# The mLSTM heads' scores and weighted values as three one-pass products of rounded parts and remainders

## What was changed

Each head's queries, keys, values and weights are split as well. ScalarE rounds queries and keys (`query_key_hi`), values (`values_hi`) and weights (`weights_hi`); GpSimd makes the remainders of keys, queries and values (`head_split_lo`), VectorE those of the weights (`weights_lo`). TensorE then adds three one-pass products for each plain product, in the same places as before. The parts lie in regions of the arena that are not in use at the time, one for the first four heads and one for the last four; keys and values are laid out anew for that. GpSimd's multiplication of the gate is put between the splits of the last two heads. Context lines are cut, and one line that follows the new layout.

```diff
@@ -83,6 +83,15 @@
+        KT_AT, V_AT, O_AT, SPLIT = 12288, 16384, 20512, 2 * (2 * S + 2 * VW + 3 * S)
+        def split_inside_arena(name, at):
+            with nc.sbuf_tensor(f"below_{name}", [P, at], F32):
+                with nc.sbuf_tensor(name, [P, SPLIT], F32R) as tensor:
+                    return tensor
+        split_in = [split_inside_arena("split_in_o", O_AT), split_inside_arena("split_in_k_and_v", KT_AT + 2048)]
         arena = sb("arena", [P, 28704])
@@ -102,6 +111,7 @@
         rout_const = sb("rout_const", [P, 2, E])
+        q_hi = sb("q_hi", [P, 2, S], F32R)
         h_hi = sb("h_hi", [P, 2, P], F32R)
@@ -157,9 +167,20 @@
         qT = words(8192, 4096).rearrange("p (c t) -> p c t", c=KC)
-        kT = words(12288, 4096).rearrange("p (c t) -> p c t", c=KC)
-        v_ext = words(16384, NT * NH * VW).rearrange("p (t h d) -> p t h d", t=NT, h=NH)
-        o_sig = words(20512, 4096).rearrange("p (t d) -> p t d", t=NT)
+        kT_of = words(KT_AT, 4096).rearrange("p (c t) -> p c t", c=KC)
+        kT = [kT_of[:, (c + KC // 2) % KC, :] for c in range(KC)]
+        v_ext = words(V_AT, NT * NH * VW).rearrange("p (x t h d) -> p x t h d", x=2, t=NT, h=2)
+        o_sig = words(O_AT, 4096).rearrange("p (t d) -> p t d", t=NT)
+        def split_parts(region):
+            parts, at = [], 0
+            for n, width in ((2, S), (2, S), (2, VW), (2, VW), (1, 3 * S), (1, 3 * S)):
+                parts.append(region[:, at:at + n * width].rearrange("p (n w) -> p n w", n=n))
+                at += n * width
+            return parts
+        k_hi, k_lo, v_hi, v_lo, p_hi, p_lo = zip(*(split_parts(region) for region in split_in))
+        q_lo = [a[:, :, :].rearrange("p k s -> p (k s)") for a in (h_hi, h_lo)]
         x_in = qT.rearrange("p c t -> p (c t)").rearrange("p (t d) -> p t d", t=NT)
@@ -249,7 +270,9 @@
         s_exp = sem("exps_ready")
-        s_p = sem("weights_ready")
+        s_p = sem("weights_then_weights_lo_ready")
+        s_head_hi = sem("q_k_k_then_values_then_weights_hi_ready")
+        s_head_lo = sem("k_q_k_q_then_values_lo_ready")
         s_av = sem("heads_multiplied")
@@ -319,6 +342,7 @@
         GROUPS = [(0, 0), (1, 0), (2, 0), (0, 1), (1, 1), (2, 1), (3, 0), (3, 1)]
+        HEAD_HI = {"k": lambda i, dc: 5 * i + 2 + dc, "v": lambda i: 5 * i + 4, "p": lambda i: 5 * i + 5}
         HEADS = [(2 * half + n, b) for half in range(2) for b in range(2) for n in range(2)]
@@ -669,34 +693,38 @@
             def head_scores(i):
-                h, b = HEADS[i]
-                tok = slice(b * S, (b + 1) * S)
                 if i:
                     pe.wait_ge(s_cols, 1)
-                pe.wait_ge(s_free, BANK_CREDIT + (8 if i < 4 else 20))
+                pe.wait_ge(s_head_lo, 5 * i + 4)
+                hi, lo = k_hi[i // 4], k_lo[i // 4]
                 for j in range(2):
+                    keys = slice(j * P, (j + 1) * P)
                     for dc in range(2):
-                        ins = pe.matmul(ps[:, 4, j * S:(j + 1) * S],
-                                        kT[:, 2 * h + dc, b * S + j * P:b * S + (j + 1) * P],
-                                        qT[:, 2 * h + dc, tok], start=dc == 0, stop=dc == 1)
+                        ins = products(ps[:, 4, j * S:(j + 1) * S],
+                                       [(hi[:, dc, keys], q_hi[:, dc, :]), (hi[:, dc, keys], q_lo[dc]),
+                                        (lo[:, dc, keys], q_hi[:, dc, :])], dc == 0, dc == 1)
                 ins.then_inc(s_st, 1)
             def head_values(i):
-                h, b = HEADS[i]
-                p = probs[:, i % 2, :]
-                pe.wait_ge(s_p, i + 1)
-                pe.wait_ge(s_free, BANK_CREDIT + (12 if i < 4 else 24))
-
-                sums = [[(p[:, 0:128], 0)], [(p[:, 128:256], 0), (p[:, 256:384], 1)],
-                        [(p[:, 384:512], 0), (p[:, 512:640], 1)], [(p[:, 640:768], 1)]]
-                for n, terms in enumerate(sums):
-                    for m, (w, j) in enumerate(terms):
-                        ins = pe.matmul(ps[:, 4 + n, 0:HD + 1], w, v_ext[:, 2 * b + j, h, 0:HD + 1],
-                                        start=m == 0, stop=m == len(terms) - 1)
-                ins.then_inc(s_av, 1)
+                half = i // 4
+                sums = [[(0, 0)], [(128, 0), (256, 1)], [(384, 0), (512, 1)], [(640, 1)]]
+                def weighted(weights, values, first, last):
+                    for n, terms in enumerate(sums):
+                        for m, (at, j) in enumerate(terms):
+                            ins = pe.matmul(ps[:, 4 + n, 0:VW], weights[:, 0, at:at + P], values[:, j, :],
+                                            start=first and m == 0, stop=last and m == len(terms) - 1)
+                    return ins
+                pe.wait_ge(s_head_lo, 5 * i + 5)
+                pe.wait_ge(s_head_hi, HEAD_HI["p"](i))
+                weighted(p_hi[half], v_hi[half], True, False)
+                weighted(p_hi[half], v_lo[half], False, False)
+                pe.wait_ge(s_p, 2 * i + 2)
+                weighted(p_lo[half], v_hi[half], False, True).then_inc(s_av, 1)
@@ -1183,9 +1211,9 @@
                 elif part == 1:
-                    act.activation(kT[:, half * 4 + c, :], bank, ACT.Copy, scale=HD ** -0.5).then_inc(s_free, 1)
+                    act.activation(kT[half * 4 + c], bank, ACT.Copy, scale=HD ** -0.5).then_inc(s_free, 1)
                 elif part == 2:
-                    act.activation(v_ext[:, c, 2 * half:2 * half + 2, 0:HD],
+                    act.activation(v_ext[:, half, c, :, 0:HD],
                                    bank.rearrange("p (h d) -> p h d", h=2), ACT.Copy).then_inc(s_free, 1)
@@ -1193,6 +1221,31 @@
                 act.activation(exps[:, i % 2, :], exps[:, i % 2, :], ACT.Exp).then_inc(s_exp, 1)
+            def query_key_hi(i):
+                h, b = HEADS[i]
+                tok = slice(b * S, (b + 1) * S)
+                act.wait_ge(s_free, BANK_CREDIT + (8 if i < 4 else 20))
+                if i:
+                    act.wait_ge(s_st, i)
+                if i == 4:
+                    act.wait_ge(s_head_lo, 20)
+                act.activation(q_hi[:, :, :], qT[:, 2 * h:2 * h + 2, tok], ACT.Copy).then_inc(s_head_hi, 1)
+                for dc in range(2):
+                    act.activation(k_hi[i // 4][:, dc, :], kT[2 * h + dc][:, tok], ACT.Copy).then_inc(s_head_hi, 1)
+            def values_hi(i):
+                h, b = HEADS[i]
+                act.wait_ge(s_free, BANK_CREDIT + (12 if i < 4 else 24))
+                if i:
+                    act.wait_ge(s_av, i)
+                act.activation(v_hi[i // 4], v_ext[:, i // 4, 2 * b:2 * b + 2, h % 2, :], ACT.Copy).then_inc(s_head_hi, 1)
+            def weights_hi(i):
+                act.wait_ge(s_p, 2 * i + 1)
+                act.activation(p_hi[i // 4][:, 0, :], probs[:, i % 2, :], ACT.Copy).then_inc(s_head_hi, 1)
@@ -1220,9 +1273,16 @@
                         evacuate(u // 2, c)
-                    if step == 0 and i < 3:
-                        head_exp(i + 1)
+                    if step == 0:
+                        weights_hi(i)
+                        if i < 3:
+                            head_exp(i + 1)
+                    if step == 1:
+                        query_key_hi(i + 1)
+                    if step == 3 and i < 3:
+                        values_hi(i + 1)
                     if step == 5 and i == 3:
+                        values_hi(4)
                         head_exp(4)
@@ -1234,8 +1294,13 @@
                         evacuate(u // 2, c)
+                    if i < 4 and step == 0:
+                        weights_hi(4 + i)
                     if i < 3 and step == 0:
                         head_exp(5 + i)
+                        query_key_hi(5 + i)
+                    if i < 3 and step == 2:
+                        values_hi(5 + i)
                     if u == 15 and c in (1, 2):
@@ -1248,7 +1313,10 @@
                     act.activation(exp_neg_m[:, :, :, :], cols[:, 1], ACT.Exp, scale=-1.0).then_inc(s_em, 1)
+                if u == 5:
+                    query_key_hi(0)
                 if u == 6:
+                    values_hi(0)
                     head_exp(0)
@@ -1591,7 +1659,7 @@
                 if i >= 2:
-                    dve.wait_ge(s_p, i - 1)
+                    dve.wait_ge(s_p, 2 * i - 3)
                 else:
@@ -1611,11 +1679,17 @@
                 if i >= 2:
-                    dve.wait_ge(s_av, i - 1)
+                    dve.wait_ge(s_head_hi, HEAD_HI["p"](i - 2))
                 x, w, s = exps[:, i % 2, :], probs[:, i % 2, :], ps[:, 4, :]
                 ins.then_inc(s_p, 1)
+            def weights_lo(i):
+                dve.wait_ge(s_head_hi, HEAD_HI["p"](i))
+                hi, lo = p_hi[i // 4], p_lo[i // 4]
+                dve.tensor_tensor(lo[:, 0, :], probs[:, i % 2, :], hi[:, 0, :].bitcast(F32), ALU.subtract
+                                  ).then_inc(s_p, 1)
```

(25 more changed lines are left out.)

## The program it belongs to

```python
def _mlstm_one_direction(q, k, v, log_i, log_f):      # chunks of 128 tokens
    ...
        w = jnp.exp(d_log - m_row[..., None])
        s = jnp.einsum("bhid,bhjd->bhij", qb, kb) * w
    ...
        num = jnp.einsum("bhij,bhjd->bhid", s, vb) + ...
        den = jnp.sum(s, axis=-1) + ...
        h = num / jnp.maximum(jnp.abs(den), jnp.exp(-m_row))[..., None]

def _mlstm_mixer(x, w_in, b_gate, norm_g, w_out):
    proj = x @ w_in
    q, k, v, o = (proj[..., j * D_MODEL:(j + 1) * D_MODEL] for j in range(4))
    ...
    h = h_fw + h_bw
    hn = (h - mu) * lax.rsqrt(var + HEAD_NORM_EPS)
    ...
    y = (jax.nn.sigmoid(o.astype(F32)) * hn).astype(x.dtype)
    return y @ w_out
```

## The kernel as it stood

| | |
|---|---|
| time, median of 3 runs | 853.91 us (853.86 to 854.09) |
| profiled execution, span | 852.7 us |
| TensorE busy | 836.8 us, 98% |
| VectorE busy | 573.8 us, 67% |
| ScalarE busy | 427.0 us, 50% |
| GpSimd busy | 147.6 us, 17% |
| granted TensorE clock | full in all 40 slices |
| chain that ended last, by engine | TensorE 89%, VectorE 8%, ScalarE 1%, DMA 1% |

### One profiled run, no edit

The page is one execution under the profiler, slowest core; times in us unless marked ns, Lnnn a source line. Parts: engine busy times, 40 slices in busy tenths (PEclk is TensorE's granted clock), DMA queues, the critical chain, the costliest instruction groups (busy, mean ns, idle before and its releaser), DMA issues.

```text
span 852.7 us, 10034 instructions
## 1 busy us (share of the span) xinstructions
PE 836.8 (98%) x4022; PEld 683.5 (80%) x4022; DVE 573.8 (67%) x731; ACT 427.0 (50%) x430; POOL 147.6 (17%) x132
## 2 busy tenths in 40 slices
PE   9999999999999999999999999999999999999996
PEld 6888888888888668888876988888888578888873
DVE  4532434356766689999997635415666699999987
ACT  4423232343531368888885231121313388888961
POOL 2400000002300113334323300000000222332213
PEclk9999999999999999999999999999999999999999
DMA  9993223111368399999979833230347599999874
GB/s 339 356 374 99 87 63 98 50 50 52 117 226 337 118 353 378 340 353 351 343 264 342 302 99 99 99 98 1 99 159 310 171 392 345 368 354 327 318 263 176
DMA packets 80693, 193.36 MB, mean 227 GB/s; under 512 B 8100, under 2 KB 8288, under 8 KB 80513
## 3 DMA queue, kind: packets, MB, share of 16 engines
q1 hardware_dynamic: 67488, 159.46, 52.0%
q0 software_dynamic: 13152, 33.19, 10.7%
HBM read 178.95 MB, written 29.38 MB: 244 GB/s over the span
## 4 chain that ended last, share of the span: by engine, by line
PE 89%; DVE 8%; ACT 1%; DMA 1%; issue 0%; SPq 0%; DVEq 0%; ACTq 0%
PE ps L516 61%; PE ps L930 10%; PE ps L871 3%; PE ps L697 2%; PE ps L682 2%; PE ps L899 1%; PE ps L579 1%; DVE xt_lo L1901 1%; DVE w_lo L1453 1%; PE ps L786 1%; DVE ps L1488 1%; DVE stats L1478 1%; PE ps L914 1%; PE ps L779 1%; DMA arena<-in_x_sample 1%; DVE arena L1495 1%
## 5 line engine op out<-in xcount | busy, mean ns | idle before, releaser
L1453 DVE TENSOR_TENSOR w_lo<-arena,w_hi 128x2048 fp32r<-128x2048 f32 x99 | 227.2, 2296 | 121.2 <-ACT w_hi L1129 119.8
L1129 ACT ACTIVATE w_hi<-arena 128x2048 fp32r<-128x2048 f32 x100 | 191.5, 1915 | 157.3 <-PE ps L516 149.8
L516 PE MATMUL ps<-w_hi,xt_hi 128*128 128x512 f32 x480 | 192.5, 401 | 0.0
L516 PE MATMUL ps<-w_hi,xt_lo 128*128 128x512 f32 x480 | 187.5, 391 | 0.0
L516 PE MATMUL ps<-w_lo,xt_hi 128*128 128x512 f32 x480 | 187.1, 390 | 0.0
L516 PE MATMUL ps<-xt_hi,w_hi 128*128 128x512 f32 (+1 forms) x304 | 116.5, 383 | 0.0
L516 PE MATMUL ps<-xt_hi,w_lo 128*128 128x512 f32 (+1 forms) x304 | 115.0, 378 | 0.0
L516 PE MATMUL ps<-xt_lo,w_hi 128*128 128x512 f32 (+1 forms) x304 | 114.9, 378 | 0.0
L516 PEld LDWEIGHTS ps<-w_hi,xt_lo 128*128 128x128 f32 x480 | 90.1, 188 | 19.3
L516 PEld LDWEIGHTS ps<-w_lo,xt_hi 128*128 128x128 f32 x480 | 90.3, 188 | 17.7
L516 PEld LDWEIGHTS ps<-w_hi,xt_hi 128*128 128x128 f32 x480 | 90.2, 188 | 17.5
(11 more groups left out here) (256 smaller groups left out, 1102.9 us busy)
## 6 DMA issues: line engine op xcount, KB each, us to landing
arena<-in_moe_w_gu SPq DMA_DIRECT2D x64, 1024.0 KB, 16.5
arena<-in_moe_w_down SPq DMA_DIRECT2D x32, 1024.0 KB, 17.5
arena<-in_mlstm_w_in SPq DMA_DIRECT2D x16, 1024.0 KB, 6.6
arena<-in_conv_w_in SPq DMA_DIRECT2D x12, 1024.0 KB, 10.5
expert_out<-ln_b POOLq DMA_DIRECT2D x8, 1024.0 KB, 13.7
arena<-expert_out SPq DMA_DIRECT2D x16, 512.0 KB, 7.1
arena<-in_mlstm_w_out SPq DMA_DIRECT2D x4, 1024.0 KB, 5.0
x_of_experts<-arena SPq DMA_DIRECT2D x8, 512.0 KB, 10.3
```

Source lines behind the costliest of these rows:

```text
L516: ins = pe.matmul(out, a, b, start=first and n == 0, stop=last and n == 2)
L1129: act.activation(w_hi[:, parity, :], raw(slot), ACT.Copy).then_inc(s_hi, 1)
L1453: dve.tensor_tensor(w_lo[:, parity, :], raw(slot), w_hi[:, parity, :].bitcast(F32), ALU.subtract).then_inc(s_lo, 1)
```

## On the chip

New time over old: 1.0137, so slower.

The changed kernel takes 865.73 us (865.5 to 866.83) against 854.0 us for the kernel before: ratio 1.0137, 95% interval 1.0124 to 1.0149. It is 11.7 us slower, where 5 us less were forecast.

The account below looks back on a forecast made before the run. TensorE was taken to set the time from 84 to 235 us, the other engines mattering only where late for it. 853.9 us less 5.8 saved plus 0.8 given back made 848.9 us, between 847.3 and 851.6.

Parts of the forecast that it names:

- the heads' products: In all 8 heads, one-pass products replacing plain ones on TensorE: 0.29 + 0.44 = 0.73 us saved a head, 5.8 us in all.
- the sum: Whole kernel: 853.9 us before, less 5.8 us saved on products, plus 0.8 us given back, makes 848.9 us.
- the stage of the heads as TensorE's own: From 84 to 235 us TensorE's products follow one another without a gap, so what they cost is paid in full.
- 0.12 us for each one-pass product: Read from 16 products of 256 columns at 475.38 to 477.30 us; gives 1.44 and 2.16 us a head.
- The give-back: Late splits at the last head's scores and at the remainders of the weights: 0.8 us lost again.
- The first of these gaps: Time between the first heads, taken as 25 us, to hold the new ScalarE and GpSimd work of a head.
- the last head's scores: Due at 206.39 us; their remainders come behind GpSimd's gate multiplication (201.00), so the fit there was called close.
- The way to "slower": Queued splits keep TensorE waiting 0.5 us before scores and values of every head: 8 x 1.0 us, 856 us; chance 0.06.

## Looking back

### Why the prediction was wrong

It said that the change would save 5 us: 5.8 us on the heads' products, 0.8 us given back where the splits come late. It was 11.7 us slower.

**The main cause wasn't in the prediction at all: the longer program moved two branches.** The change made TensorE's program 160 instructions longer. Behind each layer's experts that program jumps 402 instructions ahead. After the change TensorE is idle behind the two jumps for 4.59 and 3.74 us with nothing in the profile to release it, a 16 KB packet of the instruction queue starts within each idle time, and then the granted clock is 0.50 (1.2 GHz) for the next products, where it had been 1.00. That cost 7.6 and 5.5 us by the two traces, 13.1 us. With 96 more instructions on TensorE that only count up a semaphore, so that the shift is 256, the changed kernel took 853.63 us instead of 865.73; with 160 such instructions added to the kernel before, that one took 866.23 us instead of 854.07 (its median in the runs beside these). The split of the heads is not needed for the loss. The Trainium skill, "Runtime: NRT & Kernel Launch", "Instruction fetch mechanics", gives the rule (blocks of 256 instructions fetched in order; a jump beyond the two held waits), and the positions fit it in all four kernels. That TensorE waits for just this fetch is read from the packets' times; what the runs show is that the number of instructions ahead of the branch makes the loss and takes it away. The packet itself took 0.9 us; why TensorE was idle some 3 us longer stays open.

**The step that failed: the sum was carried to the end of the kernel.** The prediction read the stage of the heads as TensorE's own and took what was saved there off the whole time. The sum lacked a term for what a longer instruction stream does to code behind it: 13.1 us, put at nothing. The trace of the kernel before has both branches in it without a gap; that 160 instructions more would open one can't be seen there.

**The products: right.** 0.12 us for each one-pass product of 256 columns was read from another stage, and it held: 18 took 2.15 us (2.16 forecast), 12 took 1.43 us (1.44). With all splits of the last three heads cut to two columns, which leaves out part of the computation and no product, TensorE got through the heads 6.2 us earlier (5.8 forecast).

**The give-back was mis-sized: 0.8 us forecast, 5.1 us measured.** With the 96 counting instructions, and so without the loss at the branches, the kernel was only 1.1 us ahead behind the heads (217.7 us against 218.8), not 6.2, and over the whole kernel there was no measurable gain (ratio 0.9995, interval 0.9986 to 1.0005). The prediction compared sums (about 7 us of new work a head against 25 us between the first heads and 12.6 us between the last) and looked closely at the last head's scores alone. The first of these gaps was misread, 20.7 us in the chain (scores at 106.46 and 127.21), but TensorE had no wait among the first heads; and the sizes of the new work were near (GpSimd's 4.5 us a head, for which its own row gives 3.9, took 4.2). What the sums left out is the order of the queues. The wait of the last head's scores was there, 0.9 us. The larger ones came one step earlier, at the last head but one: 1.4 us for its rounded weights and 1.6 us for their remainders. The timeline of ScalarE in the changed kernel, ahead of that head's scores (start us, us, line, operation):

```profile
182.17 0.85 ACT L1223 ACTIVATE temp<-temp 128x768 f32<-128x768 f32 x1
182.92 0.61 ACT L1234 ACTIVATE q_hi<-arena 128x512 fp32r<-128x512 f32 x1
183.44 0.71 ACT L1236 ACTIVATE split_in_k_and_v<-arena 128x256 fp32r<-128x256 f32 x2
184.06 1.90 ACT L1157 ACTIVATE w_hi<-arena 128x2048 fp32r<-128x2048 f32 x1
185.98 1.28 ACT L1219 ACT_TABLE_LOAD   x1
187.27 0.60 ACT L1219 ACTIVATE arena<-ps 128x512 f32<-128x512 f32 x1
187.76 0.83 ACT L1255 ACTIVATE arena<-ps,den_rec 128x256 f32<-128x256 f32 x2
```

The last row is the scaling by the denominators. Those were ready at 184.27 us, and it started at 187.76, behind the exponentials, the roundings of queries and keys, a unit of weights and the gate. Before the change that wait was 1.1 us (188.95 to 190.02), as VectorE's reciprocal and ScalarE's scaling show:

```profile
188.77 0.18 DVE L1630 RECIPROCAL den_rec<-den 128x4 f32<-128x4 f32 x1
190.02 0.83 ACT L1202 ACTIVATE arena<-ps,den_rec 128x256 f32<-128x256 f32 x2
```

VectorE takes its work in the program's order too: behind the scaling come the head's sum and statistics, then the remainder of a weight unit (2.96 us from 190.07), and only then the weights of the next head (192.95). Behind them, and ahead of the remainders of those weights, come the exponents for the last head, on VectorE of the changed kernel as well:

```profile
179.90 1.39 DVE L1674 SCALAR_TENSOR_TENSOR temp<-arena,cols,ln_b 128x256 f32<-128x256 f32 x4
...
194.01 3.43 DVE L1674 SCALAR_TENSOR_TENSOR temp<-arena,cols,ln_b 128x256 f32<-128x256 f32 x4
```

The same four operations took 1.39 us for the head before and 3.43 us at 194 us, while GpSimd multiplied three gate tiles (its timeline, the same kernel):

```profile
190.84 6.06 POOL L2231 TENSOR_TENSOR arena<-arena,ln_g 128x512 f32<-128x512 f32 x3
```

With the 96 counting instructions in place (853.63 us), cutting ScalarE's roundings for the last three heads to two columns gave 3.1 us (850.54 us), 2.8 us at the end of the heads; cutting the remainders on GpSimd and VectorE too gave another 1.1 us (849.45 us), 2.3 us at the end of the heads. So of the 5.1 us ScalarE's roundings cost the larger part, by a little, and the other two engines the rest; these two were not told apart. TensorE's waits add up to 3.9 us of it, and what makes up the other 1.2 us stays open. That GpSimd slowed VectorE's exponents is read from the overlap of the rows: with all splits cut, the three tiles ended at 193.6 us, in the middle of these exponents, which then took 2.43 us (from 191.99). Moving the gate's multiplication was not tried, nor putting the remainders of the weights ahead of the exponents.

**The way to "slower" that the prediction named** (splits late by 1 us a head for all eight heads, 856 us) was the right kind of wait at the wrong size: 3.9 us of waits, all at two heads, and not what made the kernel slower.

### What to carry to other kernels

When a change alters the number of instructions ahead of a branch that jumps far, compare the traces at that branch before anything else: here idle time put down to "issue", an instruction packet that starts within it and a lower granted clock behind it were the signs, and the kernel padded with counting instructions until that idle time was gone showed what the change itself is worth. When work moves to engines that have time to spare, sums of busy time don't settle it (here 7 us of new work fitted into 12.6 us and still made TensorE wait): follow one round in each in-order queue and see what the new work stands in front of.

### What the runs showed of the hardware

- One jump 402 instructions ahead cost nothing or 5.5 to 7.6 us, by where it stood: TensorE was idle for 3.5 to 4.6 us although the instruction packet itself took 0.9 us, and then the products ran at a granted clock of 0.50.
- Ninety-six counting instructions among TensorE's products made no measurable difference by themselves: with them, and the branches where they had been, the first transposition behind the heads came at 217.7 us, without them at 217.9.
- Four operations of VectorE on 128x256 took 1.39 us with GpSimd idle, 3.43 us while GpSimd multiplied tiles of 128x512, and 2.43 us where those tiles ended in the middle of them. That the overlap is the cause is read from these rows; no run separates it.
